# Decay keys carried from level to level in a chunkwise recurrence, and its two widest levels computed in blocks

### What does this kernel compute?

```python
f = lb + (1.0 - lb) * jax.nn.sigmoid(pre)          # forget gate, per key channel
cum = jnp.cumsum(log_f, axis=3)
diff = cum[:, :, :, :, None, :] - cum[:, :, :, None, :, :]
decay = jnp.where(causal, jnp.exp(diff), 0.0)
scores = jnp.einsum('bhctk,bhcsk,bhctsk->bhcts', q, k, decay)   # k = 1 - f
o_intra = jnp.einsum('bhcts,bhcsv->bhctv', scores, v)
u = jnp.einsum('bhcsk,bhcsv->bhckv', k * jnp.exp(last - cum), v)
s = a * s + u                                       # from chunk to chunk; o_inter reads it
```

### What does the change do?

`Rr` is gone. Each level has a key buffer of its own: at a level the keys of one half of each pair of blocks are the previous level's times the decay (VectorE or GpSimd), and the other half is copied unchanged by ScalarE (`keep`). The last buffer is what `kt` transposes. The levels of block size 32 and 64 are computed block by block into one bank, which ScalarE copies to `Am` whole, without a mask, and the near scores are placed over it. The left-over fills are before `kt`, and `oi` is before `U`. The zeroing of the key buffers and the wide masks are gone.

```diff
-        Kl = [part([P, 4, P]) for _ in LEVELS]
-        after = at[0]
+        Kl = [None] + [part([P, 4, P]) for _ in LEVELS]
         Pp = part([P, 4, P])
-        Rr = part([P, 4, P])
...
+        def halves(x, b, s, i=None):
+
+            v = x.rearrange("p a (m s b) -> p a m s b", s=2, b=b)[:, :, :, s, :]
+            if i is None:
+                return v
+            return v[:, :, :, i:i + 1].broadcast_to([HD, 4, P // (2 * b), b])
+
+        def keys_at(n, cols):
+
+            return Kg[:, :, cols] if n == 0 else Kl[n]
+
+        def level_key(l, hh, tt, n):
+
+            return ("A", l, hh, tt, min(n, N_NEAR + 1)) if n <= len(LEVELS) else ("kt", l, hh, tt)
+
         def decay_steps(E, eng, l, hh, tt, prev, r, qs, ks, tag, step):
 
 
@@ -413,34 +425,30 @@
 
 
             cols = slice(tt * P, (tt + 1) * P)
-            if prev:
-                eng.wait_ge(*full(("kt", l, *prev)))
-            E.memset(Rr[r], 1.0)
-            step(E.tensor_copy(Pp[r], Fg[r, :, cols]))
-            yield
             for n, b in enumerate(LEVELS):
-                def halves(x, s, i=None):
-                    v = x.rearrange("p a (m s b) -> p a m s b", s=2, b=b)[:, :, :, s, :]
-                    if i is None:
-                        return v
-                    return v[:, :, :, i:i + 1].broadcast_to([HD, 4, P // (2 * b), b])
-
                 edge = b - 1 if qs == 1 else 0
+                decay = Fg[r, :, cols] if n == 0 else Pp[r]
                 if prev:
-                    eng.wait_ge(*full(("A", l, *prev, n + 1)))
-                E.tensor_tensor(halves(Ql[n][r], qs), halves(qd[r, :, cols], qs), halves(Pp[r], qs), ALU.mult)
-                E.tensor_tensor(halves(Kl[n][r], ks), halves(Kg[r, :, cols], ks), halves(Rr[r], ks), ALU.mult).then_inc(*signal(f"lev_{tag}", (l, hh, tt, n)))
-                eng.wait_ge(*made(f"lev_{tag}", (l, hh, tt, n)))
-                step(E.tensor_tensor(halves(Rr[r], ks), halves(Rr[r], ks), halves(Pp[r], qs, edge), ALU.mult))
-                step(E.tensor_tensor(halves(Pp[r], qs), halves(Pp[r], qs), halves(Pp[r], ks, edge), ALU.mult))
+                    eng.wait_ge(*full(level_key(l, *prev, n + 1)))
+                E.tensor_tensor(halves(Ql[n][r], b, qs), halves(qd[r, :, cols], b, qs), halves(decay, b, qs), ALU.mult).then_inc(*signal(f"lev_{tag}", (l, hh, tt, n)))
+                if prev:
+                    eng.wait_ge(*full(level_key(l, *prev, n + 2)))
+                if n:
+                    eng.wait_ge(*made("kept", (l, hh, tt, n, tag)))
+                E.tensor_tensor(halves(Kl[n + 1][r], b, ks), halves(keys_at(n, cols)[r], b, ks), halves(decay, b, qs, edge), ALU.mult)\
+                 .then_inc(*signal(f"lev_{tag}", ("key", l, hh, tt, n + 1)))
+                eng.wait_ge(*made(f"lev_{tag}", ("key", l, hh, tt, n + 1)))
+                if n == 0:
+                    E.tensor_copy(halves(Pp[r], b, ks), halves(decay, b, ks))
+                step(E.tensor_tensor(halves(Pp[r], b, qs), halves(decay, b, qs), halves(decay, b, ks, edge), ALU.mult))
                 yield
             last = P - 1 if qs == 1 else 0
-            E.tensor_copy(dec[r, tt, 4 * hh:4 * hh + 4], Pp[r, :, last])
+            ins = E.tensor_copy(dec[r, tt, 4 * hh:4 * hh + 4], Pp[r, :, last])
             if tt:
                 if hh:
                     eng.wait_ge(*full(("oe", l, 0)))
-                E.tensor_tensor(QP[r, tt - 1], qd[r, :, cols], Pp[r], ALU.mult)
-            E.tensor_tensor(Rr[r], Rr[r], Kg[r, :, cols], ALU.mult).then_inc(*signal(f"kr_{tag}", (l, hh, tt)))
+                ins = E.tensor_tensor(QP[r, tt - 1], qd[r, :, cols], Pp[r], ALU.mult)
+            ins.then_inc(*signal(f"kr_{tag}", (l, hh, tt)))
...
                         for n in range(len(LEVELS) + 1):
-                            ps, reader = take(("A", l, hh, tt, n))
-                            if reader:
-                                pe.wait_ge(*reader)
+                            if n <= N_NEAR + 1:
+                                ps, reader = take(("A", l, hh, tt, n))
+                                if reader:
+                                    pe.wait_ge(*reader)
                             if n == 0:
                                 pe.wait_ge(*made("fk_ready", (l, hh, 3)))
                                 pe.wait_ge(*freed_by(("qc", l, hh, 1)))
                             else:
                                 pe.wait_ge(*made("lev_f", (l, hh, tt, n - 1)))
                                 pe.wait_ge(*made("lev_b", (l, hh, tt, n - 1)))
-                            for d in range(4):
-                                kk, qq = (Kg[:, d, cols], qd[:, d, cols]) if n == 0 else (Kl[n - 1][:, d, :], Ql[n - 1][:, d, :])
-                                if n > N_NEAR:
-                                    mm = nc.tensor.matmul(ps[:, d * P:(d + 1) * P], lhsT=kk, rhs=qq, start=True, stop=True)
-                                for g in range(0, P if n <= N_NEAR else 0, NEAR):
-                                    mm = nc.tensor.matmul(ps[g:g + NEAR, d * NEAR:(d + 1) * NEAR], lhsT=kk[:, g:g + NEAR], rhs=qq[:, g:g + NEAR], start=True, stop=True)
-                            mm.then_inc(*fills(("A", l, hh, tt, n)))
+                            if n > 1:
+                                for tag in "fb":
+                                    pe.wait_ge(*made("kept", (l, hh, tt, n - 1, tag)))
+                            kk, qq = keys_at(max(n - 1, 0), cols), qd[:, :, cols] if n == 0 else Ql[n - 1]
+                            if n <= N_NEAR:
+                                tiles = [(g, d * NEAR, g, NEAR) for d in range(4) for g in range(0, P, NEAR)]
+                            else:
+                                w = LEVELS[n - 1]
+                                tiles = [(g, d * P + (g ^ w), g ^ w, w) for d in range(4) for g in range(0, P, w)]
+                            for i, (g, o, t0, w) in enumerate(tiles):
+                                d = i // (len(tiles) // 4)
+                                mm = nc.tensor.matmul(ps[g:g + w, o:o + w], lhsT=kk[:, d, g:g + w], rhs=qq[:, d, t0:t0 + w], start=True, stop=True)
+                            if n != N_NEAR + 1:
+                                mm.then_inc(*fills(("A", l, hh, tt, min(n, N_NEAR + 1))))
                             if n in FILL_STEPS[len(fill[hh, tt])]:
                                 half, *m = todo.pop(0)
                                 half(l, *m)
 
+                        for half, *m in todo:
+                            half(l, *m)
                         ps, reader = take(("kt", l, hh, tt))
                         if reader:
                             pe.wait_ge(*reader)
-                        pe.wait_ge(*made("kr_f", (l, hh, tt)))
-                        pe.wait_ge(*made("kr_b", (l, hh, tt)))
+                        for tag in "fb":
+                            pe.wait_ge(*made(f"lev_{tag}", ("key", l, hh, tt, len(LEVELS))))
+                            pe.wait_ge(*made("kept", (l, hh, tt, len(LEVELS), tag)))
                         for d in range(4):
-                            mm = nc.tensor.transpose(ps[:, d * P:(d + 1) * P], Rr[:, d, :], con[:, IDN:IDN + P])
+                            mm = nc.tensor.transpose(ps[:, d * P:(d + 1) * P], Kl[len(LEVELS)][:, d, :], con[:, IDN:IDN + P])
                         mm.then_inc(*fills(("kt", l, hh, tt)))
-                        for half, *m in todo:
-                            half(l, *m)
                         if hh == 0 and tt == 0:
                             pe.wait_ge(*freed_by(("ic", l, TT - 1)))
+                        ps, reader = take(("oi", l, hh, tt))
+                        if reader:
+                            pe.wait_ge(*reader)
+                        pe.wait_ge(*made("near_placed", (l, hh, tt)))
+                        for d in range(4):
+                            h = 4 * hh + d
+                            mm = nc.tensor.matmul(ps[HD * (d % 2):HD * (d % 2) + HD, (d // 2) * P:(d // 2 + 1) * P],
+                                                  lhsT=vC[:, tt, h * HD:(h + 1) * HD], rhs=Am[:, d, :], start=True, stop=True)
+                        mm.then_inc(*fills(("oi", l, hh, tt)))
...
+                        prev = batches[batches.index((hh, tt)) - 1] if (hh, tt) != batches[0] else None
+                        cols = slice(tt * P, (tt + 1) * P)
+
+                        def keep(n):
+
+                            b = LEVELS[n - 1]
+                            if n == 1:
+                                sc.wait_ge(*made("fk_ready", (l, hh, 3)))
+                            if prev:
+                                sc.wait_ge(*full(level_key(l, *prev, n + 1)))
+                            for r, qs, tag in ((slice(0, HD), 1, "f"), (slice(HD, P), 0, "b")):
+                                if n > 1:
+                                    sc.wait_ge(*made("kept", (l, hh, tt, n - 1, tag)))
```

(52 more changed lines are left out.)

### What does the profiler show before the change?

One profiled execution on the slowest core, in us unless ns is written; L12 is line 12 of the kernel. 1 busy time (PEld: TensorE's weight loads), 2 busy tenths in 40 slices (PEclk: granted clock), 3 DMA queues, 4 the chain that ended last, 5 costly groups with the idle time before them and its releaser, 6 DMA issues. The chain is left out here.

```text
span 1854.8 us, 24663 instructions
## 1 busy us (share of the span) xinstructions
PE 1692.5 (91%) x9810; PEld 971.9 (52%) x9810; DVE 932.2 (50%) x2000; ACT 356.3 (19%) x827; POOL 354.7 (19%) x456
## 2 busy tenths in 40 slices
PE   4999999899889979999889999998998999899986
PEld 1555655565556646454346465555555555554443
DVE  0446658968855650111256575688776652210114
ACT  2125511011020031111112561110111102211112
POOL 0000108808800000000000001582583000000000
PEclk9999999999989989999999999999998999899998
DMA  9424032042045536999952300411414444399993
GB/s 379 168 94 188 7 126 98 28 174 85 39 187 227 210 153 260 418 427 428 426 209 71 139 2 29 182 47 69 182 46 164 184 195 189 147 406 428 428 428 131
DMA packets 30506, 361.52 MB, mean 195 GB/s; under 512 B 4296, under 2 KB 5672, under 8 KB 7728
## 3 DMA queue, kind: packets, MB, share of 16 engines
q1 hardware_dynamic: 26416, 341.42, 45.2%
q0 software_dynamic: 3104, 12.13, 1.7%
q10 hardware_dynamic: 864, 6.29, 0.8%
HBM read 352.55 MB, written 15.24 MB: 198 GB/s over the span
## 5 line engine op out<-in xcount | busy, mean ns | idle before, releaser
L987 PE MATMUL bank<-sb_arena,sb_slabs 128*128 128x384 f32 (+3 forms) x2016 | 706.5, 508 | 5.1 <-ACT sb_arena L1624 5.1
L987 PEld LDWEIGHTS bank<-sb_arena,sb_slabs 128*128 128x128 f32 (+2 forms) x2016 | 385.9, 195 | 280.8 <-issue 66.3
L1706 DVE SCALAR_TENSOR_TENSOR sb_arena<-sb_slabs,sb_cv,sb_arena 128x512 f32<-128x512 f32 x238 | 159.1, 745 | 0.0
L2061 POOL DMA_INDIRECT ybuf<-sb_tmp,sb_idx x12 | 11.9, 990 | 747.4 <-ACT sb_arena L688 747.4
L565 PE MATMUL bank<-sb_slabs,sb_arena 128*64 128x512 f32 x512 | 112.4, 594 | 3.4 <-DMA sb_slabs<-in_W 3.4
L565 PE MATMUL bank<-sb_arena 128*64 128x512 f32 x512 | 112.4, 594 | 0.3 <-issue 0.3
L1682 DVE RECIPROCAL sb_arena<-sb_arena 128x384 f32<-128x384 f32 x22 | 56.1, 2550 | 93.0 <-ACT sb_arena L1451 93.0
L536 PEld LDWEIGHTS bank<-sb_arena 128*128 128x128 f32 x768 | 90.9, 199 | 18.1 <-issue 11.4
L536 PE MATMUL bank<-sb_arena 128*128 128x128 f32 x768 | 93.9, 284 | 6.4 <-DVE sb_arena L740 6.4
L987 PE MATMUL bank<-sb_tmp,sb_slabs 128*128 128x384 f32 x256 | 84.0, 488 | 2.6 <-issue 2.6
L432 POOL TENSOR_TENSOR sb_arena<-sb_arena 64x256 f32<-64x256 f32 x84 | 77.5, 923 | 0.0
(11 more groups left out here) (237 smaller groups left out, 1936.9 us busy)
## 6 DMA issues: line engine op xcount, KB each, us to landing
sb_slabs<-in_W SPq DMA_DIRECT2D x108, 2048.0 KB, 13.2
sb_arena<-in_W SPq DMA_DIRECT2D x48, 2048.0 KB, 17.9
ybuf<-in_W POOLq DMA_DIRECT2D x6, 1024.0 KB, 12.7
sb_slabs<-in_W SPq DMA_DIRECT2D x6, 1024.0 KB, 7.4
sb_arena<-ybuf ACTq DMA_DIRECT2D x6, 1024.0 KB, 18.6
sb_slabs<-in_W SPq DMA_DIRECT2D x2, 1152.0 KB, 10.0
sb_xT<-in_xT SPq DMA_DIRECT2D x1, 1536.0 KB, 22.0
out_y<-sb_arena SPq DMA_DIRECT2D x2, 768.0 KB, 3.3
```

What stands on the lines that cost most here:

```text
L987: mm = nc.tensor.matmul(out, lhsT=w, rhs=a, start=(i == 0), stop=(i == n - 1))
L1706: ins = V.scalar_tensor_tensor(sums[:, g, 0:n], w[:, k, 0:n], cv[:, 2 * k + g:2 * k + g + 1], sums[:, g, 0:n], ALU.mult, ALU.add)
L2061: po.indirect_dma_start(ybuf[l], bass.IndirectOffsetOnAxis(ap=idx[:, p:p + 1], axis=0), yg[:, p % 2, :], None, bounds_check=2 * T - 1, oob ...
```

### How fast was the old version?

| | before |
|---|---|
| time, median of 3 | 1855.85 us |
| profiled execution, span | 1854.8 us |
| TensorE busy | 1692.5 us, 91% |
| VectorE busy | 932.2 us, 50% |
| ScalarE busy | 356.3 us, 19% |
| GpSimd busy | 354.7 us, 19% |
| mean granted TensorE clock | 0.958 |

### What happened to the run time?

Faster: a run takes 3.8% less time than it did.

The kernel after takes 1784.98 us, median of 4 runs (1783.40 to 1786.43), beside 1855.09 us for the kernel before: a ratio of 0.9616, 95% interval 0.9599 to 0.9633, or 70 us less.

What follows compares the result with a forecast made beforehand. TensorE and the decay chain of VectorE and GpSimd were taken to limit the kernel in turns. Savings of 32 us in four two-fill batches and 11 us in eight three-fill batches, together 43 us, gave 1812 us, range 1797 to 1834.

Steps and rivals of the forecast that it cites:

- The direction: Whole kernel: faster at chance 0.89, within 0.3% at 0.05, slower at 0.06.
- the two-fill batches: Last recurrence batch of each half: decay chain sets the end; fewer multiplies save 8 us each, 32 us for four.
- the three-fill batches: Eight recurrence batches taken as bound by TensorE: only narrower wide levels gain, 1.4 us per batch, 11 us together.
- wide levels: TensorE's two wide levels per batch: from 1.2 us each to near 0.5 us block by block, 1.4 us per batch.
- the clock of 0.86 in the two-fill batch: Last batch of each half: 37.30 us at clock 0.86, given as a sign that the decay chain sets the end.
- The way to end slower: Recurrence levels: ScalarE's copies, queued behind gates, hold both decay engines; 67 us added, at worst about 1,912 us; slower 0.06.
- as estimated: ScalarE's key copies in the recurrence: about 0.4 us each, 0.8 us per level, fitting beside a level of about 2.7 us.

### Why was the prediction too cautious?

**The main cause.** Most of the time came from the carried keys. They shorten the decay chain, that is the multiplies by which VectorE and GpSimd make each level's queries and keys, until TensorE hardly waits for it: its waits for levels and key transpose in the first layer's recurrence fell from 22.1 to 2.1 us. With the new order and the block-wise levels but without the carried keys the kernel took 1840.56 us, 16 us less than before; with them it takes 1784.98 us, so they bring about 56 of the 70 us. With one multiply put back into each level of the kernel after it took 1820.29 us: 35 us of the gain are gone with that one multiply and its wait. The remaining 21 us are put down, by elimination, to the rest of what went with the decay factor, the running product that the kernel before kept for the keys (the opening fill and copy, the closing key multiply, the wait for the factor's single buffer); they were not taken apart.

**The direction and, for the two-fill batches, the mechanism were right.** A batch of the recurrence holds three or two merge fills, work of TensorE that does not need the chain. The forecast put the limit of the batches with two in the decay chain and saw three multiplies a level in place of four. A level went from 3.46 to 2.47 us, 0.99 us less, where one multiply was taken at 0.95 us. But the term was too small: in the first layer the two two-fill batches lost 11.4 and 10.6 us, in the second 11.3 and 10.5 us, where 8 us was taken. That is 44 us instead of 32 us for four.

**The step that failed: the three-fill batches.** They were held to be bound by TensorE, from 29.85 us busy out of 32.00 us, so that only the narrower wide levels (block sizes 32 and 64) could gain, 1.4 us a batch. The four of the first layer lost 1.5, 2.7, 6.0 and 4.9 us, 15.1 us, and those of the second 14.9 us: 30 us for the eight instead of 11 us. Of the 15.1 us the order and the wide levels alone gave 7.3 us, and the carried keys, for which nothing was taken here, 7.8 us. A busy share of 93% hid two things. At the end of each batch TensorE waited 1.2 to 2.3 us for the key transpose, which waited for the closing key multiply: the profile names VectorE's once, and in the other three rows the transpose starts 0.1 us after VectorE has ended it. And part of TensorE's busy time in two of the four batches was work at the lower clock: the branch product behind such a wait took 4.44 us instead of 2.75 us.

**The term that was left out: the clock.** Of the 37.0 us that the first layer's recurrence lost, waits of TensorE are 26.6 - 8.5 = 18.1 us and the narrower wide levels 6 x 0.93 = 5.6 us. The rest, 13.3 us, is put down to work that ran at 1.2 GHz and now runs at 2.4 GHz: TensorE's busy time in that stretch fell by 18.9 us, 13.3 us more than the narrower levels explain, and its granted clock rose from 0.93 to 0.99. Not all of it hangs on a removed wait. Ahead of the second half's first level TensorE waits 1.48 us in both kernels, and the gate behind it took 7.02 us before and 5.43 us after, 1.6 us of luck as far as the runs show. So a removed wait was worth about 1.6 times its length, (31.4 - 1.6) / 18.1. The forecast showed the clock of 0.86 in the two-fill batch and put no price on it.

**The wide levels were over-priced as a separate term.** The forecast took 1.4 us a batch for them, 11 us in the three-fill batches. At full clock they went from 2.00 to 1.07 us, 0.93 us a batch; the 1.2 us that the forecast took for one wide level was a mean over both clock levels. Done alone in the kernel before they gave 2 us (0 to 4 us): TensorE came sooner to a wait for the same chain. A saving on the engine that waits shows only where the chain leaves room for it.

**The way to end slower did not occur.** ScalarE's copies were feared to queue behind gates and hold the decay engines. They take 0.42 us each, as estimated. They do hold GpSimd, 86 us of idle time in all ahead of its key multiplies, but that costs the kernel nothing that can be seen: with the copies done by VectorE and GpSimd themselves the kernel took 1778.58 us, no slower than the change (ratio 0.9586, 0.9566 to 0.9607, beside 0.9616, 0.9599 to 0.9633). So the gain does not need ScalarE; what helps is that the keys are carried at all. But the same time comes by another way: with the copies on the two engines GpSimd no longer waits and runs most of a batch ahead, and VectorE, alone, does a level of four operations in 1.78 us. So the number of operations is not all that sets a level's length. GpSimd running ahead in the kernel before, where it waited 3.2 to 6.6 us ahead of four batches of the first layer for its single factor buffer, was not tried, and how much that alone would give stays open.

**The order gave little.** Alone in the kernel before it gave 11 us; undone in the kernel after it cost nothing (1779.94 us). It covers a wait that the shorter chain nearly removes as well: with the old order back TensorE waited 0.21 us ahead of a two-fill batch's key transpose.

### What carries over to other kernels?

Where a second pair of engines feeds TensorE level by level, read the time of one level and the waits batch by batch: a busy share of 93% can hold a wait in every batch and half-clock work behind it. Price a wait that goes with the clock it gives back. Shorten the chain of these engines first; a better order and a narrower matmul pay only in what the chain leaves.

### What did the runs show of the hardware?

A multiply of 64x256 on VectorE took 0.41 or 0.42 us while GpSimd was idle. Where the two engines ran a level side by side, in a two-fill batch of the kernel before, the last three of VectorE's four multiplies took 0.73 to 0.95 us; the first, behind a masked copy, mostly took 0.5 us, and why it was spared is not shown. With the key copies on the two engines a copy of the same size took 0.28 us with GpSimd idle and 0.71 us beside it. So moving GpSimd's work to another time shortened VectorE's levels more than taking an operation out. The Trainium skill, "SBUF — State Buffer", section "Who interferes with whom", says that a VectorE instruction with two inputs in SBUF contends with a GpSimd instruction that reads SBUF; these traces agree for three multiplies of a level, at 0.41 against, for example, 0.83 us.

That a copy is cheaper than a multiply of the same size, 0.28 against 0.41 us with VectorE alone, is told in the Trainium skill too, "VectorE: DVE Perf Modes", section "The perf-mode tier table (the rule you actually need)", which ranks a float32 copy a mode above a float32 multiply of two tensors; the trace agrees in direction.

In the first layer's recurrence of the kernel before, five of TensorE's six waits of 1.9 to 2.9 us were followed by matmuls at the lower clock. Two of the six were 1.92 us long, each ahead of a key transpose: the branch product behind one took 4.44 us and the one behind the other 2.75 us, so the length of the wait alone did not decide it.
